# C's sums on the bank of the transposes, later cache and weight loads, and the sample's row of y through DRAM

**Profile.** One profiled execution on the slowest core, in us unless ns is written; L12 is line 12 of the kernel. 1 busy time (PEld: TensorE's weight loads), 2 busy tenths in 40 slices (PEclk: granted clock), 3 DMA queues, 4 the chain that ended last, 5 costly groups with the idle time before them and its releaser, 6 DMA issues.

```text
span 495.2 us, 6927 instructions; the slowest of 8 cores (487.8 to 495.2 us)
## 1 busy us (share of the span) xinstructions
PE 472.1 (95%) x2848; PEld 353.6 (71%) x2848; DVE 379.2 (77%) x403; ACT 290.2 (59%) x369; POOL 26.9 (5%) x45
## 2 busy tenths in 40 slices
PE   6999799999999999999987999999998999999994
PEld 6997799998989755555556985757785555555552
DVE  1899969986685985899966878877731789989884
ACT  3946654654552584666643856566642487777661
POOL 0000000000000305210200000100000000000000
PEclk9899998999999999999998999999999999999999
DMA  8954320212222276988999979999648899999940
GB/s 212 323 203 146 111 86 12 87 78 86 87 85 86 94 260 228 298 277 272 300 273 304 318 256 311 332 325 347 240 89 336 257 330 340 336 346 345 331 179 22
DMA packets 15814, 110.78 MB, mean 224 GB/s; under 512 B 1853, under 2 KB 1869, under 8 KB 2855
## 3 DMA queue, kind: packets, MB, share of 16 engines
q1 hardware_dynamic: 13901, 100.04, 60.8%
q0 software_dynamic: 1440, 8.46, 5.4%
q10 hardware_dynamic: 442, 1.84, 1.0%
HBM read 105.39 MB, written 4.95 MB: 223 GB/s over the span
## 4 chain that ended last, share of the span: by engine, by line
PE 76%; DVE 12%; DMA 6%; ACT 3%; issue 1%; DVEq 0%; SPq 0%; ACTq 0%
PE pair L781 36%; PE pair L680 18%; PE pair L922 5%; DVE w_lo L434 5%; DMA w_raw<-in_weights 3%; PE aux L707 3%; DMA opening<-in_opening 3%; PE pair L937 2%; DVE hbuf L1390 2%; ACT w_hi L419 2%; PE pair L1009 1%; PE aux L994 1%; PE aux L696 1%; PE aux L964 1%; PE aux L838 1%
## 5 line engine op out<-in xcount | busy, mean ns | idle before, releaser
L434 DVE TENSOR_TENSOR w_lo<-w_raw,w_hi 128x2048 fp32r<-128x2048 f32 x68 | 154.9, 2288 | 30.2 <-ACT w_hi L419 29.3
L419 ACT ACTIVATE w_hi<-w_raw 128x2048 fp32r<-128x2048 f32 x68 | 130.0, 1913 | 38.4 <-PE pair L781 25.5
L434 DVE TENSOR_TENSOR more_lo<-more_raw,w_hi 128x2048 fp32r<-128x2048 f32 x24 | 54.8, 2291 | 11.7 <-ACT w_hi L419 11.5
L680 PE MATMUL pair<-u_hi,w_hi 128*128 128x258 f32 x272 | 57.4, 293 | 2.7 <-DVEq L1372 2.7
L419 ACT ACTIVATE w_hi<-more_raw 128x2048 fp32r<-128x2048 f32 x24 | 46.0, 1916 | 18.1 <-PE pair L781 17.9
L680 PE MATMUL pair<-u_lo,w_hi 128*128 128x258 f32 x272 | 56.1, 288 | 0.0
L680 PE MATMUL pair<-u_hi,w_lo 128*128 128x258 f32 x272 | 56.0, 288 | 0.0
L1390 DVE SCALAR_TENSOR_TENSOR hbuf<-cbuf,opening,hbuf 128x512 f32<-128x512 f32 x60 | 45.0, 750 | 2.5 <-ACT hbuf L1080 0.6
L680 PEld LDWEIGHTS pair<-u_hi,w_hi 128*128 128x128 f32 x272 | 43.1, 194 | 4.5 <-DVEq L1372 3.0
L680 PEld LDWEIGHTS pair<-u_hi,w_lo 128*128 128x128 f32 x272 | 43.5, 195 | 0.0
L680 PEld LDWEIGHTS pair<-u_lo,w_hi 128*128 128x128 f32 x272 | 43.5, 195 | 0.0
(11 more groups left out here) (326 smaller groups left out, 903.0 us busy)
## 6 DMA issues: line engine op xcount, KB each, us to landing
w_raw<-in_weights SPq DMA_DIRECT2D x69, 1024.0 KB, 10.0
more_raw<-in_weights SPq DMA_DIRECT2D x24, 1024.0 KB, 14.0
opening<-in_opening SPq DMA_DIRECT2D x2, 774.0 KB, 13.3
s_state<-in_state POOLq DMA_DIRECT2D x1, 1024.0 KB, 7.3
mem_raw<-in_mem_t POOLq DMA_DIRECT2D x1, 1024.0 KB, 10.4
out_state_new<-s_state POOLq DMA_DIRECT2D x1, 1024.0 KB, 6.8
out_state_end<-s ACTq DMA_DIRECT2D x1, 1024.0 KB, 14.9
ks_t<-in_keys_t POOLq DMA_DIRECT2D x1, 1024.0 KB, 12.9
```

The costliest lines, as they stand in the source:

```text
L419: nc.scalar.activation(w_hi[:, u % HRING, :], raw_slots[slot_of(u)], ACT.Copy).then_inc(hi_ready, 1)
L434: eng.tensor_tensor(lo_slots[slot_of(u)], raw_slots[slot_of(u)], w_hi[:, u % HRING, :].bitcast(F32), ALU.subtract).then_inc(lo_p if u in L ...
L680: last = nc.tensor.matmul(tile_sums(t)[:, h, 0:HALF], w, act[:, k, h * HALF:(h + 1) * HALF], start=(k == 0 and n == 0), stop=(k == KT - 1 ...
```

**Timings so far.**

| what | us |
|---|---|
| measured time, median of the runs | 492.18 |
| the profiled execution's own time | 497.22 |
| its span on the slowest core (core 7) | 495.2 |
| spans of the eight cores | 487.8 to 495.2 |
| busy: TensorE, VectorE, ScalarE, GpSimd | 472.1, 379.2, 290.2, 26.9 |
| DMA share and rate from 246 to 290 us | 1.00, 302 GB/s |
| DMA share and rate from 194 to 246 us | 0.86, 283 GB/s |
| the sixteen products (line 871): first and last start | 260.6 and 264.0 |
| keys, lines 922: start of the first three units, end | 267.54, 286.27 |

**Computes.**

```python
u = rmsnorm(x, norm_mix)
z, xbc, dt, pu, ga, gb = split(u @ w_in)         # one combined projection
xs, B, C = split(silu(conv4(xbc)))               # causal depthwise convolution of width 4
dt = softplus(dt + dt_bias); A = -exp(a_log)
S_t = exp(dt_t * A) * S_{t-1} + dt_t * x_t B_t^T # per head; y_t = S_t C_t + d_skip * x_t
y = grouped_rmsnorm(y * silu(z)) * ssd_norm      # prompt rows and the sample's row alike
merged = sigmoid(ga) * (y @ w_ssd_proj) + sigmoid(gb) * pool_branch(pu)
x = x + merged @ w_o
x = x + cross_attn(rmsnorm(x), mem)              # prompt: K, V = mem @ w_xk, w_xv; sample: cached K, V
x = x + relu(rmsnorm(x) @ w_up)**2 @ w_down
out = rmsnorm(x, norm_final)                     # and the states, K, V and edges
```

**Change tried.**

- C's sums and their transposes move from a PSUM pair to bank 1 of `aux`, where the transposes of the B tiles also land. The pair "c" is gone, so tile 9 no longer waits for C to be taken out. The transposes of B tiles 1 to 3 (and ScalarE's copies of them) move behind tiles 9 and 10.
- The sample's y is turned by one transpose (16 x 128) ahead of unit pw, copied by ScalarE behind gate gb, stored to DRAM and loaded back as one row of 2048, both on GpSimd's DMA queue. VectorE's gating of y moves one unit later, as does the normalising.
- The store of the final state leaves ScalarE's program for GpSimd's queue, behind key unit 0; the cached keys are loaded behind key unit 2 (before: behind pw), the cached values behind the second unit of q (before: behind key unit 0).
- The four extra slots at the end are taken up at four different units, not at once.
- Part of the last group's row work on VectorE (`own_rows(3)`) and ScalarE's split of unit pw move earlier.

```diff
-PAIR_USES = ([f"t{t}" for t in range(T_B, T_C) if t != T_AUX] + ["c"] + [f"t{t}" for t in range(T_X, TILES)] + [...
+PAIR_USES = ([f"t{t}" for t in range(T_B, T_C) if t != T_AUX] + [f"t{t}" for t in range(T_X, TILES)] + [...
...
+MORE_AT = (U_UP + 1, U_UP + 4, U_UP + 5, U_UP + 7)
...
         if u == U_UP:
-            free = [SLOT_MORE + k for k in range(MORE)] + [k for k in free if k != SLOT_U]
+            free.remove(SLOT_U)
+        if u in MORE_AT:
+            free.insert(0, SLOT_MORE + MORE_AT.index(u))
...
+            pool.wait_ge(ys_copied, 1)
+            pool.dma_start(y_bounce, y_lines[:]).then_inc(ys_out, 16)
+            pool.wait_ge(ys_out, 16)
+            pool.dma_start(y_all[S_ROW:S_ROW + 1, :], y_bounce.rearrange("f c -> (f c)").unsqueeze(0)).then_inc(ys_row, 16)
             pool.wait_ge(pool_mm, 1)
             pool.wait_ge(pu_out, 16)
             pool.dma_start(row_gain[:], a["pool_scale"].to_broadcast([R, D])).then_inc(gain_in, 16)
             pool.wait_ge(y_ready, GROUPS)
             pool.wait_ge(end_ready, GROUPS)
-            pool.wait_ge(step_done, steps_to(U_PW))
+            pool.wait_ge(step_done, steps_to(U_K[0]))
+            pool.dma_start(o["state_end"], s0[:].rearrange("p g c -> p (g c)")).then_inc(fin_out, 16)
+            pool.wait_ge(step_done, steps_to(U_K[2]))
             pool.dma_start(ks_t[:], a["keys_t"]).then_inc(cache_in, 16)
-            pool.wait_ge(step_done, steps_to(U_K[0]))
-            pool.dma_start(vs_tok[:], a["values"]).then_inc(cache_in, 16)
...
+            pool.wait_ge(step_done, steps_to(U_Q + 1))
+            pool.dma_start(vs_tok[:], a["values"]).then_inc(values_in, 16)
...
             def own_c(u):
                 if u == U_C:
-                    pe.wait_ge(pair_free[k_pair], freed)
+                    pe.wait_ge(dtr_ready, 1)
...
-                        last = nc.tensor.matmul(pairs[k_pair][0:CCN, 0, :], x[:, k, CC0:CC0 + CCN], wt[:, slot, w],
+                        last = nc.tensor.matmul(aux[0:CCN, 1, :], x[:, k, CC0:CC0 + CCN], wt[:, slot, w],
...
             own_c(U_C + 1)
-            turn_tile(1)
             gemm(T_X)
             turn_c()
-            turn_tile(2)
             for t in range(T_X, TILES):
                 if t > T_X:
                     gemm(t)
                 if t == T_X + 1:
+                    turn_tile(1)
+                if t == T_X + 2:
+                    turn_tile(2)
+                    decay_sums()
                     turn_tile(3)
-                if t == T_X + 2:
-                    decay_sums()
                 lagging(t)
...
             def sample_y():
                 pe.wait_ge(ys_ready, 1)
-                pe.wait_ge(pool_lo, 1)
-                pe.wait_ge(end_ready, GROUPS)
-                for f in range(XT):
-                    last = nc.tensor.matmul(aux[S_ROW:R, f // 4, f % 4 * P:(f % 4 + 1) * P], y_s[:, f, :], ident, start=True, stop=True)
-                last.then_inc(ys_mm, 1)
+                pe.wait_ge(mw_ready, GROUPS)
+                nc.tensor.transpose(aux[0:XT, 0, 0:P], y_s[:], ident).then_inc(ys_mm, 1)
...
+            sample_y()
             wait_parts(pe, U_PW)
...
             last.then_inc(step_done, 1)
-            sample_y()
...
             for t in range(TILES):
                 if t == T_C - 1:
                     store_turned(0)
                 if t == T_C:
                     dt_step(5)
-                    store_turned(2)
-                if t == T_X - 1:
+                if t == T_C + 2:
+                    store_turned(1)
+                if t == T_X + 1:
                     store_turned(3)
                 conv_front(t)
+                if t == T_X:
+                    store_turned(2)
...
-                if u - 4 == OWN_W[3]:
-                    act.wait_ge(end_ready, GROUPS)
-                    act.dma_start(o["state_end"], s0[:].rearrange("p g c -> p (g c)")).then_inc(fin_out, 16)
...
+                if u == U_POOLED:
+                    split_hi(act, u + 1 + AHEAD)
...
-                if u == U_YS + 1:
+                if u == U_YS:
                     act.wait_ge(ys_mm, 1)
-                    nc.scalar.activation(y_all[S_ROW:R, :].rearrange("p (b n) -> p b n", b=4), aux[S_ROW:R, :, :], ACT.Copy).then_inc(ys_row, 1)
+                    nc.scalar.activation(y_lines[:], aux[0:XT, 0, 0:P], ACT.Copy).then_inc(ys_copied, 1)
...
+                if u - 3 == OWN_W[3]:
+                    own_rows(3)
...
-                if u == U_YS + 1:
-                    dve.wait_ge(ys_row, 1)
+                if u == U_YS + 2:
+                    dve.wait_ge(ys_row, 16)
                     nc.vector.scalar_tensor_tensor(out=y_all[:], in0=y_all[:], scalar=stats[0:R, ST_INVH:ST_INVH + 1], in1=zt[:],
                                                    op0=ALU.mult, op1=ALU.mult).then_inc(yg_ready, 1)
-                if u == U_YS + 2:
+                if u == U_YS + 3:
                     dve.wait_ge(yg_std, 1)
```

More of the change, by code:

```diff
@@ L76 @@
 STATE_AT = (U_Z + 7, U_Z + 9, U_Z + 12, U_Z + 15)
-MEM_AT = U_Z + 17
+MEM_AT = U_Z + 18
 U_POOLED, U_YS = U_GB + 1, U_PW
@@ L168, in lo_count @@
     return pool, sum((v in LO_POOL) == pool for v in range(u + 1))
-PAIR_USES = ([f"t{t}" for t in range(T_B, T_C) if t != T_AUX] + ["c"] + [f"t{t}" for t in range(T_X, TILES)] + ["z0", "z1", "pu", "ga", "gb", "pw", "k0", "k1", "k2", "k3", "ssd", "v0", "o", "v1",
+PAIR_USES = ([f"t{t}" for t in range(T_B, T_C) if t != T_AUX] + [f"t{t}" for t in range(T_X, TILES)] + ["z0", "z1", "pu", "ga", "gb", "pw", "k0", "k1", "k2", "k3", "ssd", "v0", "o", "v1",
                                                "q", "v2", "v3", "pv", "xo", "up0", "up1", "up2", "up3", "down"])
@@ L324, in build @@
         xdt_s = const("xdt_s", [P, XT])
-        y_s = const("y_s", [P, XT, 2])
+        y_s = const("y_s", [P, XT])
+        y_lines = const("y_lines", [XT, P])
+        y_bounce = nc.dram_tensor("y_bounce", (XT, P), F32).ap()
         stats = const("stats", [P, 64])
@@ L340, in build @@
         const_in, own_in = (sem(n) for n in ("const_in", "own_in"))
-        edge_in, spool_in, mem_in, cache_in, gain_in, fgain_in = (
-            sem(n) for n in ("edge_in", "spool_in", "mem_in", "cache_in", "gain_in", "fgain_in"))
+        edge_in, spool_in, mem_in, cache_in, values_in, gain_in, fgain_in = (
+            sem(n) for n in ("edge_in", "spool_in", "mem_in", "cache_in", "values_in", "gain_in", "fgain_in"))
         state_in, state_out = sem("state_in"), sem("state_out")
@@ L362, in build @@
             sem(n) for n in ("smp_pre", "smp_tanh", "smp_act", "smp_mm", "smp_bc"))
-        st_scaled, st_new, st_read, ys_ready, ys_mm, ys_row = (sem(n) for n in ("st_scaled", "st_new", "st_read", "ys_ready", "ys_mm", "ys_row"))
+        st_scaled, st_new, st_read, ys_ready, ys_mm, ys_copied, ys_out, ys_row = (sem(n) for n in ("st_scaled", "st_new", "st_read", "ys_ready", "ys_mm", "ys_copied", "ys_out", "ys_row"))
         z_tanh, pu_ready, gb_ready = (sem(n) for n in ("z_tanh", "pu_ready", "gb_ready"))
@@ L486, in _ @@
                     sp.wait_ge(yt_lo_s, 1)
-                if u == U_UP:
+                if u == MORE_AT[0]:
                     sp.wait_ge(sc_mm, 1)
-                if u == U_UP + 1:
+                if u == MORE_AT[1]:
                     sp.wait_ge(step_done, steps_to(U_V[3]))
-                if u == U_UP + 3:
+                if u == MORE_AT[3]:
                     sp.wait_ge(pv_mm, 1)
@@ L508, in _ @@
             nc.gpsimd.memset(eps_col[:], EPS)
-            nc.gpsimd.memset(y_s[:], 0.0)
             for k in range(2):
@@ L575, in _ @@
             pool.wait_ge(st_read, GROUPS)
-            nc.gpsimd.tensor_tensor(y_s[:, :, 0], y_s[:, :, 0], tmp_s[:, 0:XT], ALU.add).then_inc(ys_ready, 1)
+            nc.gpsimd.tensor_tensor(y_s[:], y_s[:], tmp_s[:, 0:XT], ALU.add).then_inc(ys_ready, 1)
+            pool.wait_ge(ys_copied, 1)
+            pool.dma_start(y_bounce, y_lines[:]).then_inc(ys_out, 16)
+            pool.wait_ge(ys_out, 16)
+            pool.dma_start(y_all[S_ROW:S_ROW + 1, :], y_bounce.rearrange("f c -> (f c)").unsqueeze(0)).then_inc(ys_row, 16)
             pool.wait_ge(pool_mm, 1)
@@ L642, in own_c @@
             def own_c(u):
-                k_pair, freed = pair_of("c")
                 wait_parts(pe, u)
                 if u == U_C:
-                    pe.wait_ge(pair_free[k_pair], freed)
+                    pe.wait_ge(dtr_ready, 1)
                 for i in range(KT // 2):
@@ L656, in turn_c @@
             def turn_c():
-                k_pair, _ = pair_of("c")
                 pe.wait_ge(c_copied, 1)
                 for g in range(GROUPS):
-                    last = nc.tensor.transpose(pairs[k_pair][:, 1, g * CCN:(g + 1) * CCN], c_rows[:, g * N_STATE:(g + 1) * N_STATE],
+                    last = nc.tensor.transpose(aux[:, 1, g * CCN:(g + 1) * CCN], c_rows[:, g * N_STATE:(g + 1) * N_STATE],
                                                ident[0:CCN, 0:CCN])
@@ L687, in turn_tile @@
```

(36 more changed lines are left out.)

**Effect.** New time over old: 1.0204, so slower.

The changed kernel is slower: its ratio to the kernel before is 1.0204, 95% interval 1.0176 to 1.0232. It took 502.0 and 503.1 us beside 492.1 to 493.2 us, about 10 us more. (Two of its four timed executions, and one of the four of the kernel before, ran with some cores at a lower granted clock, at 516, 518 and 537 us; the ratio leaves these out.) The profiled execution took 503.11 us, its slowest core (core 4) 500.8 us; the other spans are 495.5 to 498.8 us, where before they were 487.8 to 495.2 us.

A forecast was written before the change was run, and what follows sets the result against it. TensorE was taken to bound the kernel (busy 472.1 of 495.2 us). About 3.5 us at key unit 0 and 1.5 us from C, less about 1 us for a new wait, gave 4 to 6 us: 487.0 us, range 482.0 to 491.5.

The forecast's parts named there:

- Key unit 0, the first of the four, starts about 5 us sooner: TensorE's start of the keys: about 3.5 us sooner by earlier weights for gate gb, about 5 us with C's 1.5 us.
- 1.7 us wait of unit pw: TensorE's wait for pw's low part: its 1.7 us goes with the state's store, which held up ScalarE's split.
- C's sums on another bank take away a wait of 2.7 us, of which 1.5 us is kept: Tile 9's 2.7 us wait for C's pair goes; tile 11 waits instead for VectorE, so 1.5 us is kept.
- Copy and two transfers take the sample's row to its place in about 11 us: Behind gate gb: the row's copy, then two dependent transfers at some 5 us each, about 11 us together.
- From the start of gating to the end of normalising 9.5 us, as before: Behind the row's arrival: gating, squares and normalising take 9.5 us, so yn comes at about 283.5 us.
- A new wait of some 2 us, entered in the sum as about 1: TensorE ends key unit 2 at about 281.5 us, yn comes at about 283.5: some 2 us, if not hidden.
- The other side, as named: Each transfer takes 10 us or more among weights, yn comes at 294, TensorE waits some 12 us: 499 us.

**Why the prediction was wrong.**

The prediction was a gain of about 5 us (487.0 us, range 482.0 to 491.5); the kernel became about 10 us slower. The direction is wrong.

**The main cause of the outcome.** The rows of y are gated and then normalised by VectorE, with squares and a root by ScalarE between the two, and TensorE transposes them behind key unit 2, the third of the four weight units that make the attention keys. The change moved the normalising one weight unit later in VectorE's program, and there it stands behind a low split of weights that has to wait for ScalarE's high split. ScalarE makes that high split only behind the squares and the root of y, so VectorE held the root at 281.79 us but began to normalise at 286.51 us (slowest core). TensorE had ended key unit 2 at 281.9 us and waited 7.0 us. Moving that one step back by a unit, with all else as changed, took the ratio to the kernel before from 1.0204 to 1.0054. Leaving out the two transfers of the sample's row instead (the row then stays zero), with the order as changed, left the wait at 7.0 us and the ratio at 1.0152.

**Key unit 0, the first of the four, starts about 5 us sooner: held in size, and the wait that was to shrink is still there.** It started 4.6 us sooner on the mean of the cores, with gate gb, which frees its PSUM pair, at 260.68 us instead of 266.25 us on the slowest. The account of it was too narrow: a 3.3 us wait for gate gb was read on the slowest core of one execution; a second core had 2.6 us, and five of the eight cores had no such wait at all. On those five, what went were the 1.7 us wait of unit pw and the products ahead of the keys. In the changed kernel TensorE waits 1.6 to 3.1 us ahead of key unit 0 on all eight cores, on seven of them for gate gb; on the slowest core ScalarE makes the gate behind a high split for which it waited 2.51 us until TensorE had ended unit pw.

**C's sums on another bank take away a wait of 2.7 us, of which 1.5 us is kept: the mechanism held, the size was too good.** Tile 9 of the convolution no longer waits; tile 11 does in its place, for VectorE to take out tile 9, as forecast, but for 1.5 to 2.4 us. So 0.3 to 1.2 us of the 2.7 us is left.

**Copy and two transfers take the sample's row to its place in about 11 us: held, but for one core.** From the first issue to the last landing it took 9.8 us on the slowest core (262.44 to about 272.3 us), 10.1 to 11.7 us on six others and 14.4 us on core 5. The first transfer, the store to DRAM, took 7.0 us and the second, the load back, 2.5 us on the slowest core; over the cores they took 6.0 to 7.0 us and 2.5 to 8.0 us. The Trainium skill, on the page "DMA: Bandwidth & Descriptors", section "Anatomy of one DMA — SWDGE (gpsimd) path", fits such a transfer as about 2.0 us plus its bytes at 436 GB/s, which for 8 KB is an estimate of 2.02 us. The second transfer comes near it on the slowest core; the first, into DRAM while the DMA engines were busy for 0.91 of the time (262 to 282 us), took over three times that, and the measurement decides.

**From the start of gating to the end of normalising 9.5 us, as before: this is the step that failed.** It took 13.6 us on all eight cores (275.24 to 288.80 on the slowest). The prediction copied the 9.5 us of the kernel before's slowest core (9.5 to 11.7 us over its cores) and started it at the row's landing. But the change moves both steps of VectorE by a unit. The gating then waited for a low split whose high part ScalarE makes behind the copy of key unit 0, at 270.6 us, so on the slowest core a sooner row would not have helped it; with the transfers left out in both, gating began at 271.0 us in its new place and at 264.4 us in its old one (mean of the cores). The normalising waited about 4.5 us behind the next split. With both steps back in their old places and the transfers kept, the stretch took 9.1 us on every core. Both moves were lines of the diff, and neither was priced.

**A new wait of some 2 us, entered in the sum as about 1: it was 7.0 us, and cost more than its length.** TensorE idle from 282 to 289 us came back at a granted clock of 0.50, the 1.2 GHz level. The transposes took 2.0 us instead of about 1.2 us, and key unit 3 took 6.9 to 8.0 us instead of 5.7 to 5.9 us: about 2.5 us more. With products of constants put into the wait at the transposes, the cores on which they filled all but 1.0 us of it kept the short times (granted clock 1.00 on the one read), so the idling did it. The wait of 1.6 to 3.1 us ahead of key unit 0 was followed by a loss as well: key units 0 to 2 took 18.8 us on the mean of the cores, not 17.4 us, with a granted clock of 0.50 from 262 to 266 us on the slowest core; on the core with the shortest of these waits they took 17.2 us at 1.00. No run kept TensorE busy there, and in the kernel before a core took 17.2 us at 1.00 behind a wait of 2.6 us, so that this idling did it is likely and not shown. The Trainium skill, page "TensorE: Matmul & The Clock Gate", section "What's actually happening", gives 1.2 GHz as the clock of an idle array, and this trace agrees with 0.50 of 2.4 GHz behind the 7 us.

**The other side, as named: wrong mechanism.** A loss was to come from transfers of 10 us or more each, at 499 us. The transfers were near the forecast and the loss came without them. They are the next bound, though: with gating and normalising both back in their old units and the transfers kept, the kernel took a ratio of 1.0076 and the gating waited for the row on all cores; with the transfers out as well, the ratio was 0.9945.

**What stays open.** In the traces the changed kernel's spans are longer by 6.9 us on the mean of the cores, in the times it is about 10 us. The profiled execution of the kernel before was itself at 497.22 us, 5 us above its median time, so the traces understate the difference; what made that one execution longer was not tried. The kernel before took 494.3 us when the other kernels were timed and 492.2 us beside the changed kernel, so small differences between the ratios above, such as 1.0204 and 1.0152, are not exact. Whether the wait of unit pw went by moving the state's store or by splitting pw earlier was not tried. Nor was it tried why the second transfer took 2.5 us on one core and 8.0 us on another; on the latter a 1 MB store of the final state was issued on the same queue 1.1 us behind it, but on three other cores too, whose loads took 3.6 to 4.9 us.

**What to carry to other kernels.**

When a change moves a step to another place in an engine's program, price what then stands in front of it on that engine, and what the other engine must do for that; the instructions' own durations can stay the same while the chain grows by 4 us. Work that stands in front of a wait which ends elsewhere can be free: here the sixteen products that turned the sample's y into its row took some 3.5 us of TensorE, and with them put back the ratio was 0.9945, the same as with neither products nor transfers, while their replacement put two transfers and a later place in VectorE's program on the path. Read waits on all cores before putting one into a sum: the 3.3 us wait ahead of the keys was that of one core, a second had 2.6 us, and five had none.

**What the runs showed of the hardware.**

Two 8 KB transfers, one behind the other while weights stream, took 9.8 to 14.4 us from the first issue to the last landing in the changed kernel, and 8.8 to 15.2 us over all cores of the four kernels traced with them: the store to DRAM took 5.8 to 7.0 us and the load back 2.4 to 8.3 us, beside 11.8 us for a 1 MB store in the same stretch on the changed kernel's slowest core. Here an idle TensorE cost more than the idle time: 7 us of it were followed by about 2.5 us lost at a granted clock of 0.50, and seven products of constants in the gap gave these back on the cores where they filled all but 1.0 us of it.
